# Six adaptive dots of a two-layer decoder trunk move from the down projection to the projections PB and O

## What was changed

Two entries of the table of dots change for layer 0. PB does 2 dots in each of its four blocks (1, 2, 1, 2 before), O does 2 in each (1 before), and the first three groups of D do 1, 1 and 0 in their three blocks (2, 1, 1 before). The total stays 80. The tiles are loaded in the same order, and each one's place in the queue follows the block in which its dot stands: just ahead of the third block after that one where the ring of five is in use.

```diff
 HALVED = (("KV", "ZV", "G", "UP", "D"), ())
 ADA_DOTS = {"ZV": (2, 3, 3, 3), "U": (1,) * 4, "Q": (1,) * 4, "GA": (3,) * 4, "GB": (3,) * 4, "PA": (3, 2, 3, 2),
-            "PB": (1, 2, 1, 2), "O": (1,) * 4, "UP": (0, 1) * 5 + (0,)}
-ADA_DOTS_DOWN = (2, 1, 1)
+            "PB": (2,) * 4, "O": (2,) * 4, "UP": (0, 1) * 5 + (0,)}
+ADA_DOTS_DOWN = (1, 1, 0)
```

## The computation

```python
D_MODEL, SEQ, DEPTH, FFN_DIM = 1024, 512, 2, 2816

def reference(x, c, positions, ada_w, ada_b, ...):
    c_act = jax.nn.silu(c)
    for l in range(DEPTH):
        mod = (c_act @ ada_w[l] + ada_b[l])[:, None, :]
        sh1, sc1, g1, sh2, sc2, g2 = jnp.split(mod, 6, axis=-1)
        h = rms_norm(x, norm1_w[l]) * (1 + sc1) + sh1
        proj = h @ w_in[l]
        q, k, v, z, gates = jnp.split(proj, [Q_END, K_END, V_END, Z_END], axis=-1)
...
        gate_a, gate_b = jnp.split(jax.nn.sigmoid(gates), 2, axis=-1)
        merged = gate_a * (y_sgu @ proj_a[l]) + gate_b * (y_attn @ proj_b[l])
        x = x + g1 * (merged @ w_out[l])
        h2 = rms_norm(x, norm2_w[l]) * (1 + sc2) + sh2
        x = x + g2 * conv_ffn(h2, ffn_w_gate[l], ffn_w_up[l], ffn_conv_w[l], ffn_conv_b[l], ffn_w_down[l])
    return rms_norm(x, final_norm_w)
```

## The kernel as it stood

| | |
|---|---|
| time, median of 2 runs | 667.04 us (665.34 to 668.75) |
| profiled execution | 667.63 us |
| its slowest core's span | 665.8 us (all cores 657.7 to 665.8) |
| TensorE (PE) busy | 597.0 us, 90% |
| VectorE (DVE) busy | 398.2 us, 60% |
| ScalarE (ACT) busy | 217.6 us, 33% |
| adaptive dots L1127, VectorE | 80, 95.8 us, 1223 ns of one |
| idle ahead of these dots | 20.0 us, of which 19.8 for the tile's DMA |
| transfers | 197.56 MB, mean 297 GB/s |
| adaptive tiles L582, median from issue to landing | 11.7 us |
| chain that ended last | PE 84%, DMA 6%, DVE 4%, SPq 4%, issue 2%, ACT 1% |

### Its profile

How to read it: one execution, slowest core, us unless ns; L and a number is a source line. 1 busy time by engine, 2 the same in 40 slices (tenths; PEclk the granted TensorE clock), 3 DMA queues, 4 the chain that set the end, 5 groups by cost and what they waited for, 6 DMA issues and landing times.

```text
span 665.8 us, 13165 instructions; the slowest of 8 cores (657.7 to 665.8 us)
## 1 busy us (share of the span) xinstructions
PE 597.0 (90%) x5526; PEld 551.8 (83%) x5526; DVE 398.2 (60%) x887; ACT 217.6 (33%) x463; POOL 16.1 (2%) x30
## 2 busy tenths in 40 slices
PE   0409999999999999799999979977999999989996
PEld 0209999998889999799999979976998889967773
DVE  1788947587767645788898869863354421241212
ACT  1427113123323100377667465312122321022212
POOL 0000001012000000000000000000000100000000
PEclk9958999999999999989999979997999999989998
DMA  7999999988799999837768899999999989999970
GB/s 230 317 336 348 311 311 336 299 280 258 241 309 338 346 322 339 311 117 256 240 247 279 227 345 345 313 339 345 345 349 321 336 285 300 336 325 332 344 292 17
DMA packets 36251, 197.56 MB, mean 297 GB/s; under 512 B 5088, under 2 KB 5728, under 8 KB 19296
## 3 DMA queue, kind: packets, MB, share of 16 engines
q1 hardware_dynamic: 35760, 196.16, 88.4%
q10 hardware_dynamic: 432, 0.55, 0.4%
HBM read 196.43 MB, written 0.26 MB: 295 GB/s over the span
## 4 chain that ended last, share of the span: by engine, by line
PE 84%; DMA 6%; DVE 4%; SPq 4%; issue 2%; ACT 1%; DVEq 0%; ACTq 0%
PE PS L721 43%; PE PS L701 14%; PE PS L702 6%; SPq L562 3%; PE PS L739 3%; PE PS L755 3%; DMA WS<-weights 3%; DMA ADA<-ada 3%; PE PS L647 3%; PE PS L844 2%; PE PS L846 2%; PE PS L845 2%; PE PS L674 2%; PE PS L857 2%; PE PS L658 1%
## 5 line engine op out<-in xcount | busy, mean ns | idle before, releaser
L721 PEld LDWEIGHTS PS<-HF,WS 128*64 128x64 f32 (+1 forms) x2164 | 184.1, 163 | 21.1 <-issue 17.6
L721 PE MATMUL PS<-HF,WS 128*64 128x66 f32 (+3 forms) x2164 | 193.3, 267 | 5.0 <-ACT HF L954 3.1
L701 PE MATMUL PS<-H,WH 128*128 128x392 f32 x352 | 104.5, 368 | 4.3 <-DVE H L1186 4.3
L1127 DVE CUSTOM_DVE_ANT_0 ADA<-ADA,COND 128x1024 f32<-128x1024 f32 x80 | 95.8, 1223 | 20.0 <-DMA ADA<-ada 19.8
L702 PE MATMUL PS<-H,WL 128*128 128x196 f32 x352 | 89.8, 255 | 0.0
L1115 DVE TENSOR_TENSOR WL<-WS,WH 128x2048 fp32r<-128x2048 f32 (+1 forms) x39 | 86.8, 2229 | 1.5 <-ACT WH L905 1.4
L905 ACT ACTIVATE WH<-WS 128x2048 fp32r<-128x2048 f32 (+1 forms) x39 | 72.3, 1867 | 39.2 <-DMA WS<-weights 37.2
L701 PEld LDWEIGHTS PS<-H,WH 128*128 128x128 f32 x352 | 67.4, 191 | 4.5 <-issue 4.5
L702 PEld LDWEIGHTS PS<-H,WL 128*128 128x128 f32 x352 | 68.5, 195 | 0.0
L701 PE MATMUL PS<-FF,WH 128*128 128x388 f32 x176 | 55.6, 385 | 6.7 <-DVE WL L1115 3.4
L1367 DVE SCALAR_TENSOR_TENSOR CV<-PS,COL,CV 128x194 f32<-128x194 f32 (+1 forms) x88 | 24.9, 345 | 50.6 <-ACT CV L997 50.6
(11 more groups left out here) (156 smaller groups left out, 717.0 us busy)
## 6 DMA issues: line engine op xcount, KB each, us to landing
WS<-weights SPq DMA_DIRECT2D x129, 1024.0 KB, 11.7
ADA<-ada SPq DMA_DIRECT2D x96, 512.0 KB, 11.7
WS<-weights SPq DMA_DIRECT2D x4, 768.0 KB, 13.4
LN<-ln SPq DMA_DIRECT2D x2, 1024.0 KB, 14.2
X<-x SPq DMA_DIRECT2D x1, 1296.0 KB, 17.4
MIXW<-mixw SPq DMA_DIRECT2D x2, 512.0 KB, 12.4
MIXB<-mixb SPq DMA_DIRECT2D x1, 784.0 KB, 10.5
CST<-consts SPq DMA_DIRECT2D x1, 768.0 KB, 28.3
```

The source lines that it names most:

```text
L701: mm(dst, WH[:, w, k, wc], x2, start=done + k == 0, stop=False)
L721: ins = mm(PS[p0:p0 + width, 2 * u.slot + j, 0:n], WS[w_slot[b]][:, k, c:c + width], src[:, done + k, c0:c0 + n], start=done + k == 0, sto ...
L1127: v.tensor_tensor_reduce(tile, tile, COND[:], 1.0, 0.0, ALU.mult, ALU.add, accum_out=ADA_SUM[:, n:n + 1]).then_inc(ada_sum, 1)
```

## Timing with the edit

Slower: a run takes 0.53% more time than it did.

The kernel with the change takes 670.85 us (median) against 667.19 us of the kernel before on the same chips: ratio 1.0053, 95% interval 1.0036 to 1.007. It is slower by half a per cent. The two medians are over all executions and the ratio is over the fast ones, in which no die lagged at a lower clock (their medians are 666.9 and 670.3 us). The prediction was 668.5 us, range 662.5 to 673.5.

A forecast was written before the change was run, and what follows sets the result against it. The prediction took TensorE to set the pace in PB and O, beside already full DMA engines, and layer 1 to stay bound by TensorE. Sum: 667.0 + 6.4 - 3.4 - 1.5 = 668.5 us, range 662.5 to 673.5.

The forecast's parts named there:

- A tile costs 1.53 us of a full queue: In PB and O, each moved 0.524 MB tile takes 1.53 us at 342 GB/s; O's last tile lands 9.2 us later.
- The last tile's landing holds up the last residual update: End of O: last tile lands at about 283.1, its dot ends at 284.3, then the update, which started at 277.88 before.
- The norm behind the update costs the same as before: Between O and the FFN: the norm, and with it the FFN, starts about 6.4 us later.
- The down projection gives back 3.4 us of waiting and 1.5 us of low clock: Down projection: TensorE's 3.4 us wait for late splits goes, plus an estimated 1.5 us of time at low clock behind it.
- Layer 1 stays bound by TensorE: Layer 1: TensorE still sets the pace; no term in the sum.
- The FFN, which was to keep its pace: FFN: it starts later but keeps its own pace; no term in the sum.
- The rival: O: transfers have more room, norm delayed only 1 us or so, down projection's whole gain stays, about 663 us; no separate chance.

The follow-up runs named there:

- short dots: The changed kernel with whole transfers, but the six moved dots run over 64 of 1024 columns; 701.90, 689.89 and 681.57 us on three chips.
- the third chip: The changed kernel itself, run as control on a chip with less TensorE clock, against the kernel before: 682.81 us, ratio 0.9988.

## Review

### Why the prediction was right, and where its steps were off

**The main cause.** The six moved tiles stand in a DMA queue that is already full in PB and O. Four of them are ahead of the first weight block of the FFN and five ahead of the second. On the slowest core of each kernel these blocks landed 5.9 and 8.0 us later (17.34 and 23.91 us behind O's first matmul, 11.40 and 15.94 us before), and the FFN started 8.1 us later (median of the cores). On one chip, cutting only the six transfers to a sixteenth shortened the stretch from O to the FFN from 35.5 to 31.0 us on one core and from 36.1 to 32.0 us on the next; cutting only the six dots to a sixteenth left it at 36.2 and 35.6 us. The dots have a smaller part in it, worked out below. The down projection gave 4.6 us back. The difference of 3.5 us is the measured slowdown (670.3 against 666.9 us, ratio 1.0053, 1.0036 to 1.007).

**The forecast as a whole: the right side, and too small.** It said 1.5 us slower, inside a range from 4.5 us faster to 6.5 us slower, and 3.4 us were measured. The gain of the down projection came out 0.3 us smaller, and the delay in front of the FFN 1.7 us larger (8.1 in place of 6.4 us).

**A tile costs 1.53 us of a full queue: right.** The prediction took 512 KB at 342 GB/s. Four tiles ahead of the first FFN block and five ahead of the second make 6.1 and 7.7 us; 5.9 and 8.0 us were measured. The Trainium skill, page "DMA: Bandwidth & Descriptors", section "Queues, rings and completion order", says that each DMA engine consumes the descriptors of a ring in ring order; the trace agrees, since each block was late by what had been put ahead of it.

**The last tile's landing holds up the last residual update: this step failed.** The prediction had the last dot wait for its tile and the update behind it, 6.4 us late. The last tile did land 8.6 us later (9.2 predicted), but the last two dots waited for nothing. What held up the update was the first FFN weight block. ScalarE's program has the split of that block ahead of squares for the norm, VectorE's has the sum of those squares, the block's low part and two dots ahead of the third residual update, and then come squares, sum and two dots once more: 11.65 us in series on five cores, up to 11.81 us on the other three, where the split of the second block held up the later squares by 0.2 us at most. Before the change the same chain had two dots fewer and took 9.36 us on the core where it could be read, and it was hidden behind TensorE's work in O.

So the terms on the slowest cores are 5.9 us for the late block, 2.3 us for the two moved dots in the chain, which the prediction put at nothing, and 0.2 us for the second block, less 0.7 us of slack that the chain had before (21.43 - 11.40 - 9.36). That makes 7.7 us, and the update came 7.7 us later. Two estimates from these numbers weigh the causes. Without the late transfers the four dots alone would put the update at 11.40 + 11.65 = 23.05 us, 1.6 us late. Without the moved dots, but with the second block as late as it was, it would start one dot, 1.1 us, earlier. The runs with short dots agree with the second: on two cores where the second block held the squares, the update came 4.2 us behind the start of its split, against 5.2 us on the three such cores with whole dots.

**The norm behind the update costs the same as before: wrong by 0.6 us.** From the last update to the FFN's first matmul it was 6.65 us before and 7.21 us after. TensorE had stood idle for 5.0 us, and the last sums of squares ran at the low one of its two levels, 1.2 GHz (granted clock 0.50 from 282.3 to 287.6 us, against 1.00 for the same sums before): two matmuls took 0.86 us against 0.49 us. The Trainium skill, page "TensorE: Matmul & The Clock Gate", section "Part 1: The HAM clock gate (the "warmup" mystery)", has the throttled clock as the default that activity releases; this stretch agrees with it.

**The down projection gives back 3.4 us of waiting and 1.5 us of low clock: right.** 4.9 us were predicted and 4.6 us measured. TensorE's waits for late splits are gone: it was idle for 3.5 us less (8.4 us before, 4.9 us after, medians of the cores) and busy for 1.2 us less (55.0 and 53.8 us). In the 13 us around the end of the stretch the granted clock rose from 0.76 to 0.81. The gain does not need the early tiles: on another chip, with the same six taken out of the down projection and put into the FFN's blocks, it took 58.1 us, against 59.9 us with only two taken out, but the FFN grew by 2.2 to 3.6 us.

**Layer 1 stays bound by TensorE: right.** 208.0 us before and 207.9 us after. The FFN, which was to keep its pace, took 106.9 and 107.6 us, a smaller difference than that between its cores.

**The rival, that the queue has room in O, the norm is hardly delayed and the time ends at 663 us: wrong where TensorE had its full clock.** In the kernel before, the stretch from PB to the FFN took 49.3 us on seven cores and 49.5 us on the eighth, TensorE's own pace and the norm. With the change it took 56.1 to 58.4 us. On a chip with less clock for TensorE the first half of the rival came true on six cores: TensorE took longer over O there (24.7 to 25.9 us, against 21.4), the blocks landed early enough, and the FFN started 6.8 to 7.2 us behind O's last matmul, against 6.7 us in the kernel before. On the two cores that had full clock in PB it started 11.5 and 12.0 us behind. So the loss shrinks as TensorE slows. Its second half did not come: the whole change is worth nothing either way on that chip (0.9988, 0.9964 to 1.0013), and not 4 us. Why the gain of the down projection does not show in the whole time there stays open, as the kernel before left no trace on that chip.

What also stays open: whether two tiles in PB alone would cost anything at full clock. The kernel that had only those ran on a chip where six cost little. By the numbers above the last update would start at 11.40 + 2 x 1.53 + 9.36 = 23.8 us in place of 21.43, so some 2.4 us late; this is an estimate.

### What to carry to other kernels

A transfer moved to a place where the DMA share is 0.99 is not moved beside the work, but ahead of all that is issued after it: count the bytes put ahead of the next block whose landing somebody waits for, and divide by the rate of the row. Then follow that block into the program order of every engine that takes it, to the work that the next stage needs, and add up what stands there in series, the moved work included. Here that was a weight block's split on ScalarE ahead of the norm's squares, and four dots on VectorE behind it; the landing of the last moved tile did not matter. A hole in the DMA share just behind the full stretch (0.23 here) is no room for it if the next issue waits for the stage that is being delayed: in the kernel before, SyncE waited up to 13.5 us there for matmuls of the FFN, which the norm has to come before.

### What the runs showed of the hardware

The granted clock of TensorE differed from chip to chip and core to core while it had work all the time. The changed kernel on the third chip, stretches of core 0 and then of core 3 (columns as before):

```profile
240.00:262.00 22.00, 22.00 (x135) 22.00 (x134) 12.32 (x21) 0.00 (x0) 0.00 (x0) 1.00 1.00 330
262.00:285.00 23.00, 23.00 (x125) 23.00 (x123) 14.23 (x28) 4.12 (x7) 0.00 (x0) 0.88 1.00 340
```

```profile
240.00:262.00 22.00, 22.00 (x123) 21.70 (x122) 11.38 (x22) 1.51 (x2) 0.00 (x0) 0.87 0.99 321
```

TensorE is busy for the whole of each stretch, yet the mean clock is 0.88 and 0.87 in two of them, and the 128 matmuls of O take 24.04 us in place of 21.39. Inside the second stretch of core 0 lie 14 us at 0.81, between the two levels:

```profile
268.00:282.00 14.00, 14.00 (x71) 14.00 (x70) 7.75 (x17) 3.14 (x6) 0.00 (x0) 0.81 1.02 351
```

So how busy TensorE is does not by itself set the granted clock in these rows. In the first traces, before and after, no such stretch is found on any core. An effect of half a per cent that rests on TensorE's pace against another engine's or the queue's can therefore vanish on another chip, as it did here.
